# A seventh expert buffer over x1's tiles, with x1 read back for the second norm, in a hybrid encoder with a mixture of experts

**Profile.** One profiled execution on the slowest core, in us unless ns is written; L12 is line 12 of the kernel. 1 busy time (PEld: TensorE's weight loads), 2 busy tenths in 40 slices (PEclk: granted clock), 3 DMA queues, 4 the chain that ended last, 5 costly groups with the idle time before them and its releaser, 6 DMA issues.

```text
span 894.9 us, 11842 instructions
## 1 busy us (share of the span) xinstructions
PE 764.7 (85%) x4700; PEld 555.0 (62%) x4700; DVE 364.2 (41%) x632; ACT 232.7 (26%) x449; POOL 157.7 (18%) x157
## 2 busy tenths in 40 slices
PE   6999999999799999999999999945999978295700
PEld 6999984774466999999999945432333333031200
DVE  4899927997676401110111023374111101010168
ACT  5214231736576522221222200030111101010100
POOL 4000001000313353334333300012011110000100
PEclk9999999999899999999999999965999999696955
DMA  8423225031100722222222087481999999999762
GB/s 327 138 78 94 77 71 190 12 68 38 45 1 14 305 86 81 83 94 84 83 83 84 1 346 313 174 328 51 376 419 424 425 420 426 425 424 424 306 249 82
DMA packets 33202, 173.36 MB, mean 194 GB/s; under 512 B 6472, under 2 KB 7032, under 8 KB 24824
## 3 DMA queue, kind: packets, MB, share of 16 engines
q1 hardware_dynamic: 28232, 161.30, 46.8%
q0 software_dynamic: 4912, 11.28, 3.4%
HBM read 162.07 MB, written 16.78 MB: 200 GB/s over the span
## 4 chain that ended last, share of the span: by engine, by line
PE 74%; DMA 14%; DVE 8%; issue 2%; ACT 1%; SPq 0%; POOLq 0%; ACTq 0%; DVEq 0%
PE PS L658 38%; DMA expert<-in_w_e 12%; PE PS L959 9%; PE PS L850 7%; PE PS L641 5%; PE PS L979 3%; PE PS L768 2%; PE PS L734 2%; PE PS L748 2%; PE PS L716 2%; DVE x_tiles L1688 1%; PE PS L811 1%; PE PS L914 1%; DVE x_tiles L1700 1%; PE PS L868 1%
## 5 line engine op out<-in xcount | busy, mean ns | idle before, releaser
L658 PE MATMUL PS<-x_hi,w_hi 128*128 128x288 f32 (+2 forms) x656 | 141.3, 297 | 9.4 <-DVE x_lo L1297 8.6
L959 PE MATMUL PS<-expert,moe_tmp 128*64 128x512 f32 (+2 forms) x576 | 116.3, 650 | 38.4 <-DMA expert<-in_w_e 37.1
L658 PE MATMUL PS<-x_lo,w_hi 128*128 128x288 f32 (+2 forms) x656 | 141.0, 297 | 0.0
L658 PE MATMUL PS<-x_hi,w_lo 128*128 128x288 f32 (+2 forms) x656 | 141.0, 297 | 0.0
L1042 ACT ACTIVATE w_hi<-raw_ring 128x1024 fp32r<-128x1024 f32 (+1 forms) x57 | 57.0, 1001 | 212.6 <-PE PS L658 207.2
L658 PEld LDWEIGHTS PS<-x_hi,w_hi 128*128 128x128 f32 x656 | 105.7, 190 | 9.7 <-POOL w_lo L461 8.6
L658 PEld LDWEIGHTS PS<-x_lo,w_hi 128*128 128x128 f32 x656 | 105.8, 190 | 0.0
L658 PEld LDWEIGHTS PS<-x_hi,w_lo 128*128 128x128 f32 x656 | 105.8, 190 | 0.0
L959 PEld LDWEIGHTS PS<-expert,moe_tmp 128*64 128x64 f32 (+2 forms) x576 | 38.9, 137 | 105.7 <-issue 103.8
L461 POOL TENSOR_TENSOR w_lo<-raw_ring,w_hi 128x1024 fp32r<-128x1024 f32 (+1 forms) x33 | 70.7, 2144 | 133.8 <-ACT w_hi L1042 133.8
L1314 DVE SCALAR_TENSOR_TENSOR conv_z<-attn_tmp,wdw,conv_z 128x576 f32<-128x576 f32 x120 | 90.6, 811 | 0.3
(11 more groups left out here) (286 smaller groups left out, 1027.0 us busy)
## 6 DMA issues: line engine op xcount, KB each, us to landing
expert<-in_w_e SPq DMA_DIRECT2D x32, 2048.0 KB, 24.7
expert<-in_w_e SPq DMA_DIRECT2D x32, 1024.0 KB, 30.8
raw_ring<-in_w_gate_t SPq DMA_DIRECT2D x24, 512.0 KB, 3.4
raw_ring<-in_w_glu_t SPq DMA_DIRECT2D x8, 512.0 KB, 4.7
raw_ring<-in_w_como_t SPq DMA_DIRECT2D x8, 512.0 KB, 3.5
heads<-in_w_out SPq DMA_DIRECT2D x1, 4096.0 KB, 14.0
x_rows<-x_tiles SPq DMA_DIRECT2D x8, 512.0 KB, 5.1
expert_out<-expert_rows SPq DMA_DIRECT2D x8, 512.0 KB, 7.2
```

Of the source, the lines that this page charges most:

```text
L658: mm = pe.matmul(half(name, s, 128, cols[s]), w[:, n % 2, at + 128 * k:at + 128 * k + 128], x[:, k, t0[s]:t0[s] + cols[s]], start=(k == 0 ...
L959: mm = pe.matmul(PS[r0:r0 + nr, 2, :].rearrange("p (s f) -> p s f", s=2), xgT[:, k, r0:r0 + nr], w13[s % NB][:, :, k, :], start=(k == 0), ...
```

**Old kernel.**

| | before |
|---|---|
| time, median of 3 runs | 903.25 us (899.1 to 903.4) |
| the profiled execution's own time / its span | 896.7 us / 894.9 us |
| TensorE busy | 764.7 us, 85% of the span |
| VectorE / ScalarE / GpSimd busy | 364.2 / 232.7 / 157.7 us |
| HBM read / written | 162.07 / 16.78 MB |
| chain that ended last: TensorE / DMA / VectorE | 74% / 14% / 8% |
| TensorE's wait for expert weights ahead of the up products | 37.1 us |

**Reference program.**

```python
def layer_norm(x, g, b):
    mu = jnp.mean(xf, axis=-1, keepdims=True)
    var = jnp.mean(jnp.square(xf - mu), axis=-1, keepdims=True)
    return ((xf - mu) * lax.rsqrt(var + EPS) * g + b).astype(x.dtype)
...
def hier_moe(x, w_group, b_group, w_router, b_router, w_e1, w_e3, w_e2):
...
    for gi in range(N_GROUPS):
        h = jax.nn.silu(jnp.einsum('md,edf->mef', xt, w_e1[gi])) * jnp.einsum('md,edf->mef', xt, w_e3[gi])
        out = out + jnp.einsum('mef,efd->md', h * combine[:, gi, :, None], w_e2[gi])
    return out.reshape(n, t, d)
...
    x1 = layer_norm(DEEPNORM_ALPHA * x + merged @ w_out, g_ln1, b_ln1)
    y = hier_moe(x1, w_group, b_group, w_router, b_router, w_e1, w_e3, w_e2)
    x2 = layer_norm(DEEPNORM_ALPHA * x1 + y, g_ln2, b_ln2)
```

**Patch.** The number of expert buffers goes from 6 to 7 and that of row buffers from 4 to 3. The seventh buffer lies over the SBUF tiles of x1, and is filled once routing is done, the stores of x1 have landed and the last transposition of x1 has been read. x1 is read back from DRAM after the last use of that buffer, behind all expert loads in SyncE's order and ahead of the second norm's weights. The scaling of x1 by alpha goes; the weights of y are divided by alpha and the norm's epsilon by alpha squared instead. The up weights are laid out by contraction tile, and moved, waited for and released in two halves of 1024 KB. Some semaphores are merged, and the two results that one merged semaphore counts are made in the same order as before (left out of the diff below).

```diff
-NB = 6
-NR = 4
+NB = 7
+NR = 3
...
+LAST_OF_6 = max(s for s in range(NE) if s % NB == 6)
...
-        we = [region(f"expert{b}", at, 6144) for b, at in enumerate((XHL, XHL + 6144, WFo, RAW + 5120, QGo, QGo + 6144))]
-        w13 = [w[:, 0:4096].rearrange("p (s k f) -> p s k f", s=2, k=KT) for w in we]
+        we = [region(f"expert{b}", at, 6144) for b, at in enumerate((XHL, XHL + 6144, WFo, RAW + 5120, QGo, QGo + 6144, QGo + 13312))]
+        w13 = [w[:, 0:4096].rearrange("p (k s f) -> p s k f", s=2, k=KT) for w in we]
...
-        xg = [region(f"rows{b}", at, 1024) for b, at in enumerate((QGo + 12800, QGo + 13824, WFo + 6144, WFo + 7168))]
+        xg = [region(f"rows{b}", at, 1024) for b, at in enumerate((QGo + 12288, WFo + 6144, WFo + 7168))]
...
-        we13 = [sem(f"we13_{i}") for i in range(NB)]
+        we13 = [[sem(f"we13_{n}_{i}") for i in range(NB)] for n in range(2)]
...
-            def load_expert_up(e, b):
-                return sp.dma_start(we[b][:, 0:4096], a["w_e13"][bass.ds(e, 1)].rearrange("a p n -> p (a n)")).then_inc(we13[b], 16)
+
+            def load_expert_up(e, b, n):
+                cols = slice(2048 * n, 2048 * n + 2048)
+                return sp.dma_start(we[b][:, cols], a["w_e13"][bass.ds(e, 1), :, cols].rearrange("a p n -> p (a n)")).then_inc(we13[n][b], 16)
...
             sp.wait_ge(order_ready, 1)
             expert_at = {}
+
+            r = STREAM[N_FIXED][1]
+            e = sp.value_load(order[0:1, r:r + 1], min_val=0, max_val=NE - 1)
+            sp.wait_ge(x1_out, 16 * 2 * NT)
+            wait_job(sp, "t4")
+            load_expert_up(e, N_FIXED, 0)
+            load_expert_up(e, N_FIXED, 1)
+            load_expert_down(e, N_FIXED)
             for u in range(NS + 1):
                 if u < NS:
...
                             expert_at[s + NB] = sp.value_load(order[0:1, r:r + 1], min_val=0, max_val=NE - 1)
+                            sp.wait_ge(e_h_first, u + 1)
+                            load_expert_up(expert_at[s + NB], s % NB, 0)
+                    for s, _, _ in STAGES[u][1]:
+                        if s + NB < NE:
                             sp.wait_ge(e_h, u + 1)
-                            load_expert_up(expert_at[s + NB], s % NB)
+                            load_expert_up(expert_at[s + NB], s % NB, 1)
...
+            sp.wait_ge(e_y, STAGE_OF[LAST_OF_6] + 1)
+            for tt in range(NT):
+                t0, nr = TILES[tt]
+                sp.dma_start(x1[0:nr, tt, :], x1_d[t0:t0 + nr]).then_inc(in_y[tt], 16)
             sp.wait_ge(e_tx, NS)
             for n, name in enumerate(("g_ln2", "b_ln2")):
                 sp.dma_start(lnbc[:, n, :], a[name].broadcast_to([128, D])).then_inc(in_ln, 16)
...
-                for s, _, _ in members(u):
-                    pe.wait_ge(we13[s % NB], 16 * (s // NB + 1))
                 for k in range(KT):
+                    if k % 4 == 0:
+                        for s, _, _ in members(u):
+                            pe.wait_ge(we13[k // 4][s % NB], 16 * (s // NB + 1))
                     for s, r0, nr in members(u):
                         mm = pe.matmul(PS[r0:r0 + nr, 2, :].rearrange("p (s f) -> p s f", s=2), xgT[:, k, r0:r0 + nr],
                                        w13[s % NB][:, :, k, :], start=(k == 0), stop=(k == KT - 1))
+                    if k == 3:
+                        mm.then_inc(e_h_first, 1)
                 mm.then_inc(e_h, 1)
...
-            act.wait_ge(x1_out, 16 * 2 * NT)
-            for tt in range(NT):
-                nr = TILES[tt][1]
-                act.activation(x1[0:nr, tt, :], x1[0:nr, tt, :], ACT.Copy, scale=ALPHA).then_inc(x1_scaled, 1)
-
...
-                act.activation(rstd[0:nr, tt % 2, 0:1], mva[0:nr, tt % 2, 1:2], ACT.Sqrt, bias=eps[0:nr, :]).then_inc(ln2_std, 1)
+                act.activation(rstd[0:nr, tt % 2, 0:1], mva[0:nr, tt % 2, 1:2], ACT.Sqrt, bias=eps_2[0:nr, :]).then_inc(ln2_std, 1)
...
-            link(dve.tensor_tensor(wsel[:, 0, :], gm[:, 6], gm[:, 7], ALU.mult))
+
+            link(dve.scalar_tensor_tensor(wsel[:, 0, :], gm[:, 6], 1.0 / ALPHA, gm[:, 7], ALU.mult, ALU.mult))
...
-            dve.wait_ge(x1_scaled, NT)
...
-                    dve.wait_ge(in_y[tt], 32)
+                    dve.wait_ge(in_y[tt], 48)
...
+            link(pool.memset(eps_2[:, :], EPS / ALPHA ** 2))
...
-    r["w_e13"] = up.transpose(0, 3, 1, 2, 4).reshape(NE, 128, 2 * KT * FE)
+    r["w_e13"] = up.transpose(0, 3, 2, 1, 4).reshape(NE, 128, 2 * KT * FE)
```

More of the change, by code:

```diff
@@ L148, in program @@
         eps = sb("eps", [128, 1])
+        eps_2 = sb("eps_2", [128, 1])
         warm = sb("warm", [128, 1])
@@ L274, in program @@
         in_small = sem("in_small")
-        in_conv = sem("in_conv")
         in_rope = sem("in_rope")
@@ L302, in program @@
         tap_done = [sem(f"tap_done{c}") for c in range(4)]
-        kr_raw = sem("kr_raw")
-        kr_parts = sem("kr_parts")
+        kr_read = sem("kr_read")
         lat_sum = sem("lat_sum")
         conv_sum = sem("conv_sum")
-        conv_inv = sem("conv_inv")
-        conv_raw = sem("conv_raw")
-        conv_sq_sum = sem("conv_sq_sum")
+        conv_dev = sem("conv_dev")
         fold_ready = sem("fold_ready")
         mean_read = sem("mean_read")
-        conv_std = sem("conv_std")
         route_const = sem("route_const")
@@ L353, in program @@
         mask_ready = sem("mask_ready")
-        count_read = sem("count_read")
-        rank_read = sem("rank_read")
+        route_read = sem("route_read")
         order_ready = sem("order_ready")
@@ L359, in program @@
         flag_ready = sem("flag_ready")
-        x1_scaled = sem("x1_scaled")
-        we13 = [sem(f"we13_{i}") for i in range(NB)]
+        we13 = [[sem(f"we13_{n}_{i}") for i in range(NB)] for n in range(2)]
         we2 = [sem(f"we2_{i}") for i in range(NB)]
@@ L367, in program @@
         e_h = sem("e_h")
+        e_h_first = sem("e_h_first")
         e_silu = sem("e_silu")
@@ L377, in program @@
         ov_chain = sem("ov_chain")
-        ov_hits = sem("ov_hits")
-        ov_table = sem("ov_table")
         ov_tabs = sem("ov_tabs")
@@ L419, in read_of @@
                 "glu_b": (glu_sig, i + 1), "glu_a": (glu_raw, i + 1), "q": (lat_raw, i + 1), "kv": (lat_raw, i + 4),
-                "kr": (kr_parts, 1), "kr_sum": (kr_raw, 1), "q_ss": (lat_std, 1), "kv_ss": (lat_std, 2), "mk": (mem_proj, i + 5),
-                "mv": (mem_proj, i + 9), "mq": (mem_proj, i + 1), "conv_mean": (mean_read, 1), "conv_var": (conv_raw, 1),
+                "kr": (kr_read, 1), "kr_sum": (kr_read, 2), "q_ss": (lat_std, 1), "kv_ss": (lat_std, 2), "mk": (mem_proj, i + 5),
+                "mv": (mem_proj, i + 9), "mq": (mem_proj, i + 1), "conv_mean": (mean_read, 1), "conv_var": (conv_dev, 1),
                 "un": (qk_ready, 2 * i + 2), "ur": (ur_raw, i + 1), "uk": (qk_ready, 2 * i + 10), "uv": (qk_ready, i + 17),
-                "c": (ln1_res, i + 1), "t": (x1T_ready, i + 1), "l": (lg_ready, i + 1), "rank": (rank_read, 1), "table": (tab_ready, 1),
-                "count": (count_read, 1),
+                "c": (ln1_res, i + 1), "t": (x1T_ready, i + 1), "l": (lg_ready, i + 1), "rank": (route_read, 2), "table": (tab_ready, 1),
+                "count": (route_read, 1),
             }[kind]
@@ L513, in _ @@
                 if name == "glu_a0":
-                    sp.dma_start(U[:, :, PSEG, 0:PAD], a["conv_state_T"]).then_inc(in_conv, 16)
-                    sp.dma_start(wdw[:, :, :], a["w_dw_T"]).then_inc(in_conv, 16)
+                    sp.dma_start(U[:, :, PSEG, 0:PAD], a["conv_state_T"]).then_inc(in_small, 16)
+                    sp.dma_start(wdw[:, :, :], a["w_dw_T"]).then_inc(in_small, 16)
                     for dst, key in ((vec, "conv_vec"), (gqa, "g_qa_T"), (gkva, "g_kva_T"), (bgate, "b_gate_T")):
@@ L553, in _ @@
             for s in range(4):
-                load_expert_up(s, s)
+                load_expert_up(s, s, 0)
+                load_expert_up(s, s, 1)
                 load_expert_down(s, s)
@@ L564, in _ @@
                     wait_job(sp, "c4")
-                    load_expert_up(4, 4)
+                    load_expert_up(4, 4, 0)
+                    load_expert_up(4, 4, 1)
                     load_expert_down(4, 4)
@@ L569, in _ @@
                     sp.dma_start(x1_d[c * T + t0:c * T + t0 + nr], x1[0:nr, tt, :]).then_inc(x1_out, 16)
-            load_expert_up(5, 5)
+            load_expert_up(5, 5, 0)
+            load_expert_up(5, 5, 1)
             load_expert_down(5, 5)
@@ L700, in _ @@
                     pe.wait_ge(fold_ready, 1)
-                    pe.wait_ge(kr_parts, 1)
+                    pe.wait_ge(kr_read, 1)
                     for s in range(2):
@@ L813, in _ @@
                 mm.then_inc(job_done, 1)
-            pe.wait_ge(conv_sq_sum, 1)
+            pe.wait_ge(conv_sum, 2)
             total("conv_var", 1, csq)
@@ L1000, in _ @@
                 rank_rows(PS[:, 6, :]).then_inc(ov_rank, 1)
-                pe.wait_ge(ov_hits, 1)
```

(45 more changed lines are left out.)

**Estimate beforehand.** The DMA engines were taken to bound the kernel from the end of the first expert stage to the last expert weights. The terms -7.6 - 4.7 + 2 + 1 = -9.3 us gave 894 us, between 889 and 899.5.

**Effect.** The kernel needs nearly the same time, 0.43% less.

| | before | changed |
|---|---|---|
| time, median (runs) | 900.62 us (7) | 895.58 us (7) |
| profiled execution / its span | 896.7 / 894.9 us | 896.4 / 894.6 us |
| TensorE's wait for expert weights ahead of the up products | 37.1 us | 30.0 us |
| ratio to before, 95% interval | | 0.9957 (0.9938 to 0.9977) |

By the ratio that is 0.43% or 3.9 us; the two medians lie 5.0 us apart, as the runs of the kernel before scatter more (896.39 to 903.4 us, against 894.46 to 898.16). Timed a second time with the kernel before beside it, the changed kernel took 0.9973 (0.9959 to 0.9987), 2.4 us.

The account below looks back on a forecast made before the run.

Parts of the forecast that it names:

- within 0.5%: Whole kernel: the predicted outcome that the time stays within 0.5% of before, chance 0.12.
- One expert less in the stream: Expert weight stream: the seventh buffer takes out 3.15 MB, at 412 GB/s 7.6 us less.
- Release in halves: First expert stage: the first reload starts half way through its 9.37 us of matmuls, 4.7 us sooner.
- Seventh load against the first gather: Start of the experts: the load shares DMA engines with the 3.73 us gather, costing 2 us on the path.
- Read back: Tail: 2.36 MB of x1, 5.7 us at 412 GB/s, mostly hidden; 1 us charged to the first y read.
- The strongest way to slower: Stream at 401 GB/s, +6 us; gather slowed 5 us; read back in full, 5.7 us; near 908 us; slower 0.05.

**Why the prediction was right in its range and wrong in its terms.**

The range of 889 to 899.5 us held the 895.58 us, and the way, to faster, was right. But the gain of 0.43%, or 0.27% timed again, falls into "within 0.5%", which had a chance of 0.12 against 0.83 for faster. The forecast was a gain of 9.3 us; the ratios give 3.9 and 2.4 us. That 895.58 lies so near the forecast 894 is luck: the forecast started from a median of 903.25 us, and later medians of the kernel before lay between 898.5 and 900.6, so the base fell by 3 to 5 us and stood in for gain that did not come.

**The main cause.** The seventh buffer takes one expert's 3.15 MB out of a stream of weights that fills the DMA engines, and that ends the last expert product 6 to 7 us sooner after the first gather (at +229.3 and +230.2 us, counted from that gather's issue, instead of +236.5 and +236.6). Reading x1 back then returns about 4.5 us of it: from the last product to VectorE's first add it takes 14.3 and 14.5 us instead of 10.0 and 9.7. What is left, 1.5 to 2.7 us at the end of the traces, agrees with the 2.4 us of the second timing; the first timing gives a little more.

**One expert less in the stream, -7.6 us: close.** Seven buffers with whole loads moved the end of the last product by 6.7 us (+229.8), before any halves. One reading ahead of this step was wrong: the prediction has TensorE wait for weights from the end of the first stage on, but over 627 to 696 us its own row shows TensorE busy for 68.31 of 68.80 us, and all of the 37.1 us of waits for up weights come later. What the step needs, that the DMA engines are full there (a share of 0.99), holds.

**Release in halves, the first reload 4.7 us sooner: this step failed.** With the up weights in halves but six buffers and no read back, the kernel took 1.0007 times the time before (0.9988 to 1.0027), and the last product ended at +235.7 us, 0.8 us sooner. On top of seven buffers the traces show nothing (+229.3 and +230.2 against +229.8); the times leave room for up to 3 us, with overlapping intervals. The traces show where 4.7 us went. The start was sooner by only 3.2 us (in the changed kernel the reload at 627.25, the product's end at 630.50; on six buffers the same), because the first half of the matmuls fell on a granted clock of 0.50 over 620 to 624 us and 0.70 over 624 to 628, the lower level of 1.2 GHz for most of it, and took 6.8 of the 10.0 us. The stream of 1024 KB loads then ran at 420 GB/s over 640 to 826 us, with halves on six and on seven buffers, and at 423 with whole loads, before the change and on seven buffers; 0.7% of 186 us is 1.3 us. And the end is not the stream's end. With halves on six buffers the down product of the last four-expert stage began 1.8 us sooner after the first gather than before, which is about what these two leave; but it came behind a wait of 3.5 us instead of 1.3, at a granted clock of 0.68 instead of 1.00, and took 5.37 us instead of 3.63. In the changed kernel the weights are in by about 836 us, and TensorE works on to 842.94: the last wait that counts is for the up weights of the last four-expert stage, 25 us of products ahead of the end. With whole loads that stage's product ran from 813.44 to 823.40 us; with halves its second part waited until 817.79 and ended at 822.99. The loop issues all first halves of a stage's successors ahead of any second half, so that stage's last second halves queue behind two first halves (2.1 MB) of the stage after it. At 420 GB/s 2.1 MB are 5.0 us, an estimate, and the wait ended 4.4 us later. That last reading is from the order of issue; another order was not tried.

**Seventh load against the first gather, +2 us: too high.** The gather took 3.95 us instead of 3.73, in six traces with the seventh load 3.83 to 3.99; the load was issued 2.9 us after the gather, and the engines moved 133 GB/s over 616 to 618 us, where the gather ends, against 416 to 432 over 620 to 624.

**Read back, +1 us: this step failed too.** The prediction saw DMA engines busy 0.48 of 844 to 858 us and took the idle part as room. But the read back can't start when the engines fall idle: it waits until the last user of the buffer is done, and so it was issued at 838.3 us, after a gap at 128 GB/s and 6 us before the last scatter. The 2.36 MB of x1 and the 1 MB of norm weights behind them then shared the engines with that scatter, which took 7.97 us instead of 3.23. With the read back left out (and x1 out of the sum), the norm weights still loading as late, the scatter took 3.19 us and the trace ended 4.1 us sooner after the first gather. With every tile read twice the first add came 6.9 us later, and the kernel took 904.98 us, 1.0062 times the time before. In the times, leaving it out was worth less, 0.9948 against 0.9957 and 0.9973, or 0.8 to 2.2 us, with intervals that overlap; so that the read back costs is shown by the traces, and its size in an unprofiled execution, 1 to 4 us, stays open. Issued behind the y reads it let the scatter through in 3.13 us, but the first add then waited for x1, and the time shows no clear gain (0.9958, against 0.9957 and 0.9973).

The Trainium skill, in "DMA: Bandwidth & Descriptors", section "Issuing engines are not separate DMA queues", says that DMAs started from different engines run on the same 16 engines and interleave. The trace agrees: the scatter is GpSimd's and the read back SyncE's, and the one went from 3.23 to 7.97 us behind the other.

**The strongest way to slower** in the prediction, to near 908 us, needed a slow stream, a slow gather and a read back in full. The stream at 420 instead of 423 GB/s and the gather took little; the read back came near to full. It was the right thing to fear, and the sum had it at under a quarter of what the traces show.

**What the prediction did not see:** these kernels, which do the same work up to there, reach the experts up to 6 us apart from one profiled execution to the next (611.2 to 617.0 us), in step with how many dips of TensorE's granted clock lie ahead of them. That isn't the change's doing: with everything of the change but its buffers, halves and read back, the kernel took 1.0001 times the time before (0.9990 to 1.0012), in spite of a profiled execution with two more dips. Nor did its executions lie differently: over 900.5 us, at a mean granted clock of 0.925 to 0.928, were 3 of 12, and 4 of 23 of the kernel before beside it. Whether dips are a little more common in the kernels with seven buffers is not settled by ten traces.

**What to carry to other kernels.**

When bytes are taken out of a saturated stream by using a buffer twice, ask when the second use can begin: here a reload that had to wait for the last user of the buffer arrived just when the next critical transfer did, and the idle share read from the profile before was no room for it. When a stream is cut short, look for the chain that takes over as the end; here it was 25 us of products behind the last up weights. And, as the order of issue suggests here, a finer release can help only if the queue's order lets the piece that is needed first also come first.

**What was not expected of the hardware.**

SyncE spent its time on issuing instead of on waiting. What SyncE waited for (us in total, times, longest), first before the change and then after it:

```profile
SPq L499 <- PE PS L959: 105.9, 13, 24.4
SPq L502 <- PE PS L979: 52.4, 13, 18.7
```

```profile
SPq L495 <- PE PS L975: 35.2, 13, 8.6
...
SPq L498 <- PE PS L997: 17.9, 5, 3.9
```

On these two lines SyncE waits 53 us for TensorE instead of 158. Instead its issue instructions take long, a median of 0.74 us for an up half and 1.99 us for down weights, up to 4.4 us, where most took 0.33 before. That comes with the halves and not with the seventh buffer: on seven buffers with whole loads the medians are 0.34 and 0.33 us, with halves on six buffers 1.26 and 1.99. Nor do the bytes under way alone explain it: a load of the changed kernel lands 27 to 28 us after its issue (medians), at 420 GB/s 11 to 12 MB under way, but before it was 29 to 33 us at 423 GB/s, 12 to 14 MB; both are estimates from these numbers. Why the issues of the smaller loads take longer stays open. Since the DMA engines stay at a share of 1.01, the long issues were not seen to cost anything by themselves.
